# Up products of twelve MLP chunks in seven-product form, with the input's block sums streamed from memory

## The chip, the cores and the metric

The kernel runs on one core of a Trainium2 chip. The metric is the device time of one execution in microseconds, as the median of several runs; smaller is better. The engines named below are TensorE (PE, its weight loads PEld), VectorE (DVE), ScalarE (ACT), GpSimd (POOL) and SyncE (SP), which issues nearly all DMAs. Each engine executes its own instructions in the order in which they are written and waits for the others through semaphores.

## The reference, cut to what matters

Two layers of an encoder work on 1152 tokens (1024 of a prompt, 128 of running streams) of width 1024. The first mixes by a gated linear recurrence, the second by differential attention; each ends in an MLP with a squared rectifier and 4096 hidden channels. The change concerns the MLPs alone.

```python
def sqrelu_mlp(x, w_up, w_down):
    return jnp.square(jax.nn.relu(x @ w_up)) @ w_down
...
        x = layer_norm(DEEPNORM_ALPHA * x + mix.astype(x.dtype), ln_g[layer, 0], ln_b[layer, 0])
        x = layer_norm(DEEPNORM_ALPHA * x + sqrelu_mlp(x, w_up[layer], w_down[layer]).astype(x.dtype),
                       ln_g[layer, 1], ln_b[layer, 1])
```

## The kernel before

**Precision.** Every fp32 factor of a large product is held as a high part rounded to the matrix engine's fp32r type and a low part, the rest. A product takes three passes (`PASSES`: high-high, high-low, low-high). For weights ScalarE makes the high part (a copy from `raw` to `wsplit[:, slot, 0]`), GpSimd the low part (a "split", a subtraction, to `wsplit[:, slot, 1]`); for activations ScalarE and VectorE do the same. `raw` and `wsplit` have four slots of 128 x 1024.

**An MLP** goes through eight chunks of 512 hidden channels. Tokens are nine tiles of 128: eight of the prompt, the ninth holds the sample streams. The input of the MLP lies transposed in SBUF with its high and low parts (`xt`).

*Up, all chunks* (`up`, `quarter_cols`, L1757): for each of 4 blocks of 128 hidden channels and each of 3 groups of 384 tokens, 8 x 3 matmuls of 384 columns into one PSUM bank. VectorE rectifies the bank into `hsq` (L2719), ScalarE squares it into `Hq`, and the sample's part into `Hs`.

*Down, first and last chunk* (`down`): plain products, 12 matmuls of 512 columns per tile and half of the output; VectorE adds each to the residual `X`. Those of chunk 0 (L1955) also wait for the four splits of its down weights.

*Down, the six middle chunks* (`factored`, a loop of six): the hidden block (512 channels by 1024 tokens, as 2 x 2 quarters) and the weight quarters are combined so that seven products of 24 matmuls (`DOWN`, D0 to D6 here, "W0" to "W6" in the code) replace eight. GpSimd makes four sums of weight quarters in `raw` (T1 to T4, L1059), the sums of hidden quarters in `Z` and `Hq` (L1062) and the splits (L1055). ScalarE makes high parts of weights (L1448) and of hidden sums (`hu`, L1451), VectorE their low parts (`hidden_low`, L2726), and VectorE adds the products to the residual (`added`, L2736), two tiles at a time. The sample's products go by themselves (L2058) into a bank that `sample_added` frees (L2741).

**Order.** No scheduler is at work: each engine's order is the order of the code, and lists (`SUMS`, `HIGHS`, `LOWS`, `BANKS`, `EMPTIED`) turn it into semaphore counts. On GpSimd the order in a middle chunk is W0, T1, W1, T2, a hidden sum, W2, a hidden sum, W3, hidden sums 2, the sample's, T3, hidden sums 3 and 4, W4, W5, T4, W6, and then the four splits of the next chunk's up weights. SyncE loads each weight quarter when its `raw` slot is free. Around chunk 0 (`after_norm`) the norm, the transposes and the first up products interleave; the last transposes of the input come some 20 us before chunk 0's down part.

Of the kernel before, what the change touches and what calls it, by code (L numbers as in the profile page):

```python
# [8 lines left out]
ALU = mybir.AluOpType  # L9
# [70 lines left out]
def encoder_step(nc, x_prompt, x_sample, state_gla, cache_k, cache_v, w_in, w_gate, b_gate, g_norm_a,  # L80
# [21 lines left out]
    XTT = at("xt_tiles", O_XT, [P, TILES, 2, KT, P], F32R)  # L102
    cst = at("cst", O_C, [P, C_END])
# [34 lines left out]
    Hs12U = at("Hs12U", O_E + 7168, [P, 2, 2, P], F32R)  # L138

# [103 lines left out]
    o_scr = nc.dram_tensor("o_scr", (TILES, P, D), F32, kind="Internal").ap()  # L243
    kv_dst = [[k_prompt[0].rearrange("(t p) h c d -> t p (h c d)", p=P)[t] for t in range(PT)]
# [28 lines left out]
    gl_lo = sem("gl_lo")  # L273
# [2747 lines left out]
```

## Time and profile before

| | us |
|---|---|
| median of 3 runs | 2867.1 (2866.39 to 2867.31) |
| profiled execution | 2865.13 |
| its span, first to last instruction | 2863.2 |
| TensorE busy | 2792.9 (98%) |
| VectorE / ScalarE / GpSimd busy | 1471.8 / 928.8 / 1221.1 |
| mean granted TensorE clock | 0.993 of full speed |

The two MLPs fill about 590 to 1240 us and 2110 to 2780 us of the span. Busy times of TensorE are the union of overlapping matmuls whose ends are modelled, so the pace of a row of matmuls is read from starts, not from the duration of one. A row of the timeline gives the start, the length, the engine, the line of the kernel, the operation, the output and inputs, the shape and the count, and in brackets how long the engine had been idle and who released it.

### The profile page before, as it was taken

Reading aid. Unit: us, or ns where it says so; the run is one execution under the profiler, and the core shown is the slowest. Engines: PE = TensorE matmul, PEld = TensorE weight load, DVE = VectorE, ACT = ScalarE, POOL = GpSimd, SP = SyncE. Lnnn points to the kernel's source line nnn. Section 1 sums busy time; section 2 is a strip of 40 time slices with the busy share of each in tenths; the row PEclk is TensorE's granted clock in tenths of the full one; section 3 lists DMA queues with packets and bytes.
Section 4 is the critical chain, followed back from the end, with each engine's and each line's share of the span. In section 5 each row is a group of like instructions: output and inputs, shape, how many; then the busy total and the mean of one; then the engine's idle time right before and its main releaser. Section 6 shows DMA issues by size and latency. Waiting matters only on the chain. (4 is left out here: it accounts for less than half of the span.)

```text
span 2863.2 us, 41149 instructions
## 1 busy us (share of the span) xinstructions
PE 2792.9 (98%) x15356; PEld 2475.8 (86%) x15356; DVE 1471.8 (51%) x2232; ACT 928.8 (32%) x1870; POOL 1221.1 (43%) x1135
## 2 busy tenths in 40 slices
PE   8999999999999999999999999998999999999997
PEld 8878777899889998998888788877899899989996
DVE  2155855642664356538412577754452553465347
ACT  2153251231223222323101288753241232222232
POOL 2111161532665455625212177742342554555534
PEclk9999999999999999999999999999999999999998
DMA  4111225110210122121242445384111201211021
GB/s 135 60 30 48 84 90 207 58 37 23 59 52 13 52 59 59 28 75 37 78 131 89 141 129 161 99 344 184 52 52 30 59 24 35 59 59 37 22 74 67
DMA packets 207284, 223.94 MB, mean 78 GB/s; under 512 B 42912, under 2 KB 151712, under 8 KB 207152
## 3 DMA queue, kind: packets, MB, share of 16 engines
q1 hardware_dynamic: 207152, 222.16, 24.2%
q8 instruction: 85, 1.39, 0.2%
q14 instruction: 47, 0.39, 0.0%
HBM read 184.90 MB, written 37.22 MB: 78 GB/s over the span
## 5 line engine op out<-in xcount | busy, mean ns | idle before, releaser
L1757 PE MATMUL ps<-xt,wsplit 128*128 128x384 f32 x5184 | 904.6, 335 | 1.4 <-DVE xt L2315 1.4
L1757 PEld LDWEIGHTS ps<-xt,wsplit 128*128 128x128 f32 x5184 | 899.1, 188 | 3.0 <-DVE xt L2315 1.7
L952 POOL TENSOR_TENSOR wsplit<-raw,wsplit 128x1024 fp32r<-128x1024 f32 x140 | 336.9, 2412 | 852.9 <-ACT wsplit L1253 794.6
L1774 PE MATMUL ps<-wsplit,xt 128*128 128x512 f32 x2160 | 497.0, 391 | 0.0
L1774 PEld LDWEIGHTS ps<-wsplit,xt 128*128 128x128 f32 x2160 | 404.2, 188 | 89.3 <-issue 6.5
L2082 PE MATMUL ps<-wsplit,hu 128*128 128x512 f32 x2016 | 465.3, 391 | 0.0
L2082 PEld LDWEIGHTS ps<-wsplit,hu 128*128 128x128 f32 x2016 | 377.5, 188 | 80.8 <-DVE x_res L2741 3.2
L2719 DVE TENSOR_SCALAR hsq<-ps 128x384 f32<-128x384 f32 x144 | 80.3, 558 | 476.8 <-PE ps L1757 476.8
L1253 ACT ACTIVATE wsplit<-raw 128x1024 fp32r<-128x1024 f32 x136 | 142.5, 1056 | 517.5 <-PE ps L1774 192.3
L1055 POOL TENSOR_TENSOR wsplit<-raw,wsplit 128x1024 fp32r<-128x1024 f32 x84 | 207.5, 2476 | 222.3 <-ACT wsplit L1448 222.3
L2736 DVE TENSOR_TENSOR x_res<-x_res,ps 128x1024 f32<-128x1024 f32 x168 | 199.8, 1211 | 49.5 <-PE ps L2082 46.1
L1955 PE MATMUL ps<-wsplit,hT 128*128 128x512 f32 x864 | 197.5, 390 | 0.0
L1955 PEld LDWEIGHTS ps<-wsplit,hT 128*128 128x128 f32 x864 | 162.0, 188 | 33.3
L1442 ACT ACTIVATE Hq<-hsq 128x384 f32<-128x384 f32 x96 | 50.5, 526 | 284.0 <-DVE hsq L2719 284.0
L1059 POOL TENSOR_TENSOR raw<-raw 128x1024 f32<-128x1024 f32 x48 | 136.5, 2844 | 0.0
L1133 POOL TENSOR_TENSOR stats<-stats,cst 128x1 f32<-128x1 f32 x160 | 97.5, 609 | 90.7 <-ACT PR L1624 83.1
L2726 DVE TENSOR_TENSOR hu<-Hq,hu 128x512 fp32r<-128x512 f32 x96 | 122.0, 1299 | 5.4 <-DVE hsq L2719 5.4
L1448 ACT ACTIVATE wsplit<-raw 128x1024 fp32r<-128x1024 f32 x84 | 88.2, 1050 | 105.2 <-POOL raw L1059 105.2
L2547 DVE SCALAR_TENSOR_TENSOR x_res<-x_res,ps 128x512 f32<-128x512 f32 x72 | 49.1, 685 | 134.7 <-PE ps L1955 69.9
L2726 DVE TENSOR_TENSOR hu<-Z,hu 128x512 fp32r<-128x512 f32 x72 | 111.2, 1558 | 7.5 <-ACT hu L1451 3.4
L2878 DVE TENSOR_REDUCE stats<-ps 128x1 f32<-128x256 f32 (+7 forms) x128 | 93.8, 752 | 38.1 <-PE ps L2151 37.2
L1624 ACT ACTIVATE PR<-ps,stats 128x256 f32<-128x256 f32 (+7 forms) x128 | 94.9, 743 | 42.3 <-DVE stats L2878 41.3
(226 smaller groups left out, 3554.0 us busy)
## 6 DMA issues: line engine op xcount, KB each, us to landing
raw<-in_w_up SPq DMA_DIRECT2D x64, 512.0 KB, 4.3
raw<-in_w_down SPq DMA_DIRECT2D x64, 512.0 KB, 3.7
Kc<-in_cache_k SPq DMA_DIRECT2D x7, 2048.0 KB, 11.8
Vc<-in_cache_v SPq DMA_DIRECT2D x7, 2048.0 KB, 9.7
raw<-in_w_in_a SPq DMA_DIRECT2D x24, 512.0 KB, 3.8
out<-kvs SPq DMA_DIRECT2D x36, 256.0 KB, 2.0
raw<-in_w_kv SPq DMA_DIRECT2D x16, 512.0 KB, 4.7
kqd<-out SPq DMA_DIRECT2D x64, 128.0 KB, 2.7
```

The source lines that it names most:

```text
L952: nc.gpsimd.tensor_tensor(wsplit[:, slot, 1, :], raw[:, slot, :], wsplit[:, slot, 0, :].bitcast(F32), ALU.subtract).then_inc(lo_done, 1)
L1055: nc.gpsimd.tensor_tensor(wsplit[:, W_SLOT[j], 1, :], raw[:, w_part(j), :], wsplit[:, W_SLOT[j], 0, :].bitcast(F32), ALU.subtract).then_in ...
L1059: nc.gpsimd.tensor_tensor(raw[:, out, :], raw[:, a, :], raw[:, b, :], ALU.subtract).then_inc(sums_made, 1)
L1133: ins = fn(*a)
L1253: nc.scalar.activation(wsplit[:, slot, 0, :], raw[:, slot, :], ACT.Copy).then_inc(hi_done, 1)
L1624: nc.scalar.activation(PR[:, s % 4, c, 0:w], ps[:, 2 * c:2 * c + 2, :].rearrange("p a n -> p (a n)")[:, 0:w], ACT.Exp, bias=mx[:, s % 2, c ...
L1757: last = nc.tensor.matmul(ps[0:M, b, 0:GW], st, xt[:, ng, c, k, :], start=(k == 0 and i == 0), stop=(k == KT - 1 and i == 2))
L1774: last = nc.tensor.matmul(ps[:, u % 6, :], tile_of(xt, a, 2 * j + k, grp * GROUP + t), wsplit[:, (g + j) % 4, c, k * 512:(k + 1) * 512], s ...
L1955: last = nc.tensor.matmul(ps[:, (v + t) % 6, :], hT[:, a, 2 * kp + k, tok:tok + P], wsplit[:, q, b, k * 512:(k + 1) * 512], start=(kp == 0 ...
L2082: last = nc.tensor.matmul(ps[:, bank + t, :], HU[j % 3][:, a, kt, t * P:(t + 1) * P], wsplit[:, W_SLOT[j], b, kt * 512:(kt + 1) * 512], st ...
L2726: nc.vector.tensor_tensor(HU[j % 3][:, 1, kt, :], h_part(j, kt), HU[j % 3][:, 0, kt, :].bitcast(F32), ALU.subtract).then_inc(lows_made, 1)
L2736: nc.vector.tensor_tensor(x, x, ps[:, bank + t:bank + t + 2, :], ALU.add).then_inc(part_free, 2)
```

## The change

In the six middle chunks of both MLPs the up products, too, become seven products (`UP`, U0 to U6) of four k-blocks x two channel blocks x three passes, each matmul 512 prompt tokens wide. U1, U3 and U5 read blocks of the input itself; U0, U2, U4 and U6 read sums of input blocks ("terms" 0 to 3). These sums are made once per layer while chunk 0's down part runs: GpSimd adds high and low parts of the input and forms four sums for each of four k-blocks (`input_sums`), ScalarE and VectorE split them (`input_high`, `input_low`, two buffers `TU`), SyncE stores them to `t_scr`. In every middle chunk SyncE loads the terms back (`terms_in`, four loads of 512 KB per term) into the place of a quarter of the input (tiles 4 to 7, k-blocks 0 to 3), which is stored beforehand (`b12_scr`) and put back before the last chunk.

The weights' sums S1 to S4 for the up part are GpSimd's work as T1 to T4 are, with seven more splits. The sample's tile is the stationary operand of 48 matmuls of 256 columns per chunk (`sample_term`), whose result is squared and then transposed by four matmuls. Products accumulate in PSUM over several U, and VectorE adds banks into the hidden quarters 22, 12 and 21 in `Hq` (`quarter`); quarter 11 is rectified by ScalarE from PSUM. The last chunk's up weights come in quarters of another layout (`U_LAST`). The lists of the order are made anew (`SUMS`, `MADE` in place of `HIGHS`, `FULL` in place of `BANKS`). The first of the six middle chunks stands outside the loop. Cut to its core:

```diff
+    UP = [(0, None, 4, True), (None, (0, 0), 0, True), (1, None, 6, True), (None, (4, 4), 4, False),
+          (2, None, 6, False), (None, (0, 4), 0, False), (3, None, 6, False)]
+    U_SLOT = (0, 1, 2, 3, 0, 1, 2)
+    U_RAW = (3, 0, 0, 3, 0, 2, 1)
...
+    X_TERMS = {0: (0, 1, True), 1: (0, 0, True), 5: (1, 0, False), 6: (2, 1, False)}
+    X_BANK, TURN_BANK = 2, 3
...
+        def terms_in(lay, d, n, xm):
+
+            for a in range(4):
+                if n and a < 3:
+                    sp.wait_ge(terms_used, 12 * d + (12 * NST * lay + 3 * (n - 1) + a + 1))
+                elif n:
+                    sp.wait_ge(part_full, so_far(lay, d, FULL, ("u", 2 * n - 2, 1)))
+                sp.dma_start(term_slot(xm, a).bitcast(F32), t_scr[n, a]).then_inc(slot_in[a], 16)
...
+                terms_in(lay, d, 0, xm)
+            terms_in(lay, d, 1, xm)
+            terms_in(lay, d, 2, xm)
+            down_quarter(0, "U4")
+            down_quarter(3, "U3")
+            down_quarter(2, "U5")
+            down_quarter(1, "U6")
+            terms_in(lay, d, 3, xm)
+            for q, what in ((3, "T3"), (1, "D4"), (0, "T4"), (2, "D6")):
+                sp.wait_ge(sums_made, so_far(lay, d, SUMS, what))
+                up_quarter(q, up)
...
+            for i in range(UNITS - 1):
+                if i in (0, 4):
+                    for q in (i // 2, i // 2 + 1):
+                        sp.wait_ge(lo_done, g + 4 + q + 1)
+                        up_quarter(q, up_quarters(lay, 0, 1))
+                kt, n = i // 4, UNIT_T[i % 4]
+                sp.wait_ge(lows_made, units_so_far(lay, LOWS, i + 1))
+                sp.dma_start(t_scr[n, kt], TU[:, i % 2].bitcast(F32)).then_inc(scratch_out[i % 2], 16)
+                if i == 12:
+                    sp.wait_ge(scratch_out[0], stored + 16 * 7)
+                    sp.wait_ge(input_saved, 16 * (lay + 1))
+                    sp.wait_ge(lows_made, units_so_far(lay, LOWS, 14))
+                    sp.wait_ge(t_full, TU_UP[lay] + 12)
+                    terms_in(lay, 0, 0, xm)
...
+                first_weights(lay, d)
+            unit(lay, d, "U", 1)
+            summed("U1")
+            weights(0, 3, 0)
+            unit(lay, d, "U", 2)
+            pool.wait_ge(raw_in[2], 16 * (loads - 1))
+            weights(3, 2, 0)
+            unit(lay, d, "U", 3)
+            summed("U2")
+            weights(0, 0, 1)
+            unit(lay, d, "U", 4)
+            unit(lay, d, "U", 5)
+            unit(lay, d, "U", 6)
+            pool.wait_ge(raw_in[0], 16 * loads)
+            unit(lay, d, "D", 0)
             pool.wait_ge(raw_in[1], 16 * loads)
             weights(0, 1, 0)
-            unit(1)
+            unit(lay, d, "D", 1)
             pool.wait_ge(raw_in[3], 16 * loads)
             weights(0, 3, 0)
-            pool.wait_ge(up_sq, 12 * d + (12 + UPS * lay + 9))
-            hidden(Z[:, 0, :], Hq[:, 0, 512:1024], Hq[:, 2, 512:1024], ALU.add)
-            unit(2)
-            pool.wait_ge(up_sq, 12 * d + (12 + UPS * lay + 12))
-            hidden(Z[:, 1, :], Hq[:, 1, 512:1024], Hq[:, 3, 512:1024], ALU.add)
-            unit(3)
+            for kt in range(2):
+                made(("q22", kt))
...
+            made("sample")
             hidden(hs12[:], Hs[:, 0:2, :], Hs[:, 2:4, :], ALU.add)
             weights(1, 1, 3)
+            made(("q21", 1))
             for kt in range(2):
...
+
+            def joined(i, t, ks):
+                nc.gpsimd.tensor_tensor(TB[:, i, :].rearrange("p (t n) -> p t n", n=P), xm[:, t:t + 4, 0, ks, :].bitcast(F32),
+                                        xm[:, t:t + 4, 1, ks, :].bitcast(F32), ALU.add).then_inc(sums_made, 1)
+
...
+                    if kt:
+                        pool.wait_ge(lows_made, units_so_far(lay, LOWS, 4 * kt - 4 + split))
+                    joined(i, t, ks)
+                step(0, 1, 0, 8 * kt + 2)
+                step(1, 1, 3, 8 * kt + 5)
+                step(3, 3, 0, 8 * kt + 6)
+                step(2, 2, 3, 8 * kt + 7)
+
+        def sample_difference(lay):
...
-            for j in range(4, 8):
+            pool.wait_ge(t_free, max(e[0] for e in after_norm(lay) if e[1] == "tr") + 1)
+            input_sums(lay, (0,))
+            for j in (4, 5):
                 split_lo(g + j)
-            for j in range(8, 12):
+            input_sums(lay, (1,))
+            for j in (6, 7):
                 split_lo(g + j)
-            with pool.Fori(0, NST) as d:
+            input_sums(lay, (2, 3))
+            sample_difference(lay)
+            first_weights(lay, 0)
...
+            weights(lay, d, "D", 2)
+            for kt in range(2):
+                summed((1, kt))
+                hidden(1, kt)
+            used_up("turned")
+            nc.scalar.activation(Hs[:].rearrange("p k n -> p (k n)"), ps[:, TURN_BANK, :], ACT.Copy).then_inc(scalar_made, 1)
+            made("sample")
+            nc.scalar.activation(HsU[:, 0], Hs[:], ACT.Copy).then_inc(scalar_made, 1)
+            positive(21, 6)
+            square(21)
             act.wait_ge(raw_in[3], loads)
-            act.wait_ge(t_full, turns + 12)
-            weights(3)
-            summed((1, 1))
...
+                act.wait_ge(sums_made, units_so_far(lay, SUMS, 8 * (i // 4) + 4 + i % 4 + 1))
+                if i >= 2:
+                    act.wait_ge(scratch_out[i % 2], 16 * (TILES + 8 * lay + i // 2))
+                nc.scalar.activation(TU[:, i % 2, 0, :], TB[:, (0, 1, 3, 2)[i % 4], :], ACT.Copy).then_inc(scalar_made, 1)
...
+                for j, (term, source, bank, begins) in enumerate(UP):
+                    pe.wait_ge(sums_made, so_far(lay, d, SUMS, f"U{j}"))
+                    if j == 6:
+                        sample_term(6)
+                    for kt in range(4):
...
+                dve.wait_ge(scalar_made, units_so_far(lay, MADE, i + 1))
+                if i < UNITS - 1:
+                    nc.vector.tensor_tensor(TU[:, i % 2, 1, :], TB[:, (0, 1, 3, 2)[i % 4], :], TU[:, i % 2, 0, :].bitcast(F32),
+                                            ALU.subtract).then_inc(lows_made, 1)
...
             def downs(c, scale=None):
                 for v, (nh, t) in enumerate((nh, t) for nh in range(2) for t in range(TILES)):
                     residual(2 * TILES * c + (GU_MLP[lay] + v), t, nh, scale, bank=v % 6)
+                    if v:
+                        input_low(v - 1)
...
+                def quarter(q, m, j, copied=None):
+
+                    h = h_quarter(q, m)
+                    a = h if copied is None else h_quarter(21, m)
+                    filled(("u", j, m))
+                    nc.vector.tensor_tensor(h, a, ps[:, UP[j][2] + m, :], ALU.add).then_inc(part_free, 1)
...
+                for j in range(2):
+                    for kt in range(2):
+                        hidden_low(j, kt)
+                for m in range(2):
+                    quarter(21, m, 6)
                 sample_low(0, HsU, Hs)
```

On GpSimd the entry into the first MLP, where the split of a weight quarter is `wsplit<-raw,wsplit`: before, the eight splits of chunk 0's down and chunk 1's up weights follow the norm directly.

```order
L1014 TENSOR_TENSOR stats<-stats,cst 128x1 x3
L1025 TENSOR_TENSOR x_res<-x_res,lng 128x1024 x3
L952 TENSOR_TENSOR wsplit<-raw,wsplit 128x1024 x8
L1100 UNCONDITIONAL_BRANCH
L1100 ISA
```

Now the sums of the input (`tb`) stand between the norm, the two pairs of splits and the first up weights.

```order
L1147 TENSOR_TENSOR x_res<-x_res,lng 128x1024 x3
L1248 TENSOR_TENSOR tb<-xm_57 128x512 x4
L1253 TENSOR_TENSOR tb<-tb 128x512 x4
L1074 TENSOR_TENSOR wsplit<-raw,wsplit 128x1024 x2
L1248 TENSOR_TENSOR tb<-xm_57 128x512 x4
L1253 TENSOR_TENSOR tb<-tb 128x512 x4
L1074 TENSOR_TENSOR wsplit<-raw,wsplit 128x1024 x2
L1248 TENSOR_TENSOR tb<-xm_57 128x512 x4
L1253 TENSOR_TENSOR tb<-tb 128x512 x4
```

The splits of down quarters 2 and 3 (the second pair) moved behind sixteen sums.

On SyncE at the same place, from chunk 0's down weights on, now:

```order
L793 DMA raw<-in_w_down 128x2x512 x4
L846 DMA b_scr<-xm_57 1024x1x512
L804 DMA raw<-in_w_up 128x4x256 x2
L855 DMA t_scr<-tu 128x1024 x4
L804 DMA raw<-in_w_up 128x4x256 x2
L855 DMA t_scr<-tu 128x1024 x9
L813 DMA xm_57<-t_scr 128x2x512 x4
L855 DMA t_scr<-tu 128x1024 x3
```

The stores of the units (`t_scr<-tu`) share the queue with two pairs of up quarters and with the four loads of term 0; before, weight loads alone stood here.

On ScalarE in the first of the middle chunks, from the rectified products of U5 to the copies of hidden 2 (`hu_81`, `hu_82`, `hu_83` are the three buffers of hidden high parts), now:

```order
L1655 ACTIVATE Hq<-ps 128x512 x2
L1703 ACTIVATE hsm<-ps 128x512
L1663 ACTIVATE Hq<-Hq 128x512 x2
L1706 ACTIVATE hsm<-hsm 128x512
L1666 ACTIVATE hu_81<-Hq 128x512 x2
L1619 ACTIVATE wsplit<-raw 128x1024
L1666 ACTIVATE hu_82<-Z 128x512 x2
L1717 ACTIVATE Hs<-ps 128x512
L1719 ACTIVATE HsU<-Hs 128x512
L1658 ACTIVATE Hq<-Hq 128x512 x2
L1663 ACTIVATE Hq<-Hq 128x512 x2
L1619 ACTIVATE wsplit<-raw 128x1024
L1666 ACTIVATE hu_83<-Z 128x512 x2
```

The last row but one is the high part of D3's weights; it stands behind the rectified and squared quarter 21. Before, the same piece read:

```order
L1445 ACTIVATE Hs<-hsq 128x128
L1478 ACTIVATE HsU<-Hs 128x512
L1480 REGISTER_ALU
L1448 ACTIVATE wsplit<-raw 128x1024
L1433 REGISTER_ALU
L1451 ACTIVATE hu_80<-Z 128x512
```

There the last square and the sample's copy were all that stood ahead of D3's weights.

On GpSimd in the same chunk, around the splits of D2 and D3 (the row of two):

```order
L1180 TENSOR_TENSOR raw<-raw 128x1024
L1192 TENSOR_TENSOR Z<-Hq 128x512 x2
L1176 TENSOR_TENSOR wsplit<-raw,wsplit 128x1024 x2
L1192 TENSOR_TENSOR Z<-Z,Hq 128x512 x2
L1192 TENSOR_TENSOR hs_85<-Hs 128x256
L1180 TENSOR_TENSOR raw<-raw 128x1024
L1192 TENSOR_TENSOR Z<-Hq,Z 128x512 x2
```

Before, the first hidden sum stood ahead of W2 and the second between W2 and W3; what follows W3 stands as it did.

## Rows read from the trace of the kernel before

**Rows 1.** Page, engines' busy time: us, share of the span, instructions.

```profile
PE 2792.9 (98%) x15356; PEld 2475.8 (86%) x15356; DVE 1471.8 (51%) x2232; ACT 928.8 (32%) x1870; POOL 1221.1 (43%) x1135
```

**Rows 2.** Waits from 700 to 1200: line waited for; us in total, times, longest.

```profile
PEld ps L2082 <- DVE x_res L2741: 1.3, 5, 0.3
```

**Rows 3.** Timeline, a middle chunk: VectorE's first rectified blocks, and the next chunk's first.

```profile
761.61 0.56 DVE L2719 TENSOR_SCALAR hsq<-ps 128x384 f32<-128x384 f32 x1 [2.89 <-PE ps L1757]
...
765.77 0.56 DVE L2719 TENSOR_SCALAR hsq<-ps 128x384 f32<-128x384 f32 x1 [3.60 <-PE ps L1757]
...
855.29 0.56 DVE L2719 TENSOR_SCALAR hsq<-ps 128x384 f32<-128x384 f32 x1 [2.89 <-PE ps L1757]
```

**Rows 4.** Timeline, TensorE: transposes, a row of 512-column matmuls, a 256-column one.

```profile
571.83 2.78 PE L1747 MATMUL ps<-cst,x_res 128*128 128x128 f32 x24
...
814.01 21.92 PE L2082 MATMUL ps<-wsplit,hu 128*128 128x512 f32 x96
...
1760.40 0.28 PE L2149 MATMUL ps<-KD,QS 128*128 128x256 f32 x1
1760.52 0.23 PE L2151 MATMUL ps<-mrow 128*128 128x128 f32 x1
```

**Rows 5.** Groups by shape, 700 to 1200: busy us, mean ns; idle before, releaser.

```profile
L1055 POOL TENSOR_TENSOR wsplit<-raw,wsplit 128x1024 fp32r<-128x1024 f32 x37 | 91.3, 2473 | 91.0 <-ACT wsplit L1448 91.0
L1059 POOL TENSOR_TENSOR raw<-raw 128x1024 f32<-128x1024 f32 x21 | 59.7, 2844 | 0.0
L1448 ACT ACTIVATE wsplit<-raw 128x1024 fp32r<-128x1024 f32 x39 | 40.9, 1049 | 46.3 <-POOL raw L1059 46.3
...
L1451 ACT ACTIVATE hu<-Z 128x512 fp32r<-128x512 f32 x36 | 22.6, 627 | 33.5 <-POOL Z L1062 33.5
...
L1062 POOL TENSOR_TENSOR Z<-Z,Hq 128x512 f32<-128x512 f32 x12 | 18.0, 1520 | 0.0
L1062 POOL TENSOR_TENSOR Z<-Hq 128x512 f32<-128x512 f32 x12 | 15.5, 1293 | 87.8 <-ACT Hs L1445 87.8
...
L2741 DVE TENSOR_TENSOR x_res<-x_res,ps 128x512 f32<-128x512 f32 x16 | 10.4, 674 | 0.0
```

**Rows 6.** Timeline of that chunk: lows of hidden sums beside an idle, and a busy, GpSimd.

```profile
803.99 0.69 DVE L2726 TENSOR_TENSOR hu<-Z,hu 128x512 fp32r<-128x512 f32 x1 [0.23 <-DVE hsq L2719]
...
810.27 2.48 POOL L1055 TENSOR_TENSOR wsplit<-raw,wsplit 128x1024 fp32r<-128x1024 f32 x1 [0.32 <-ACT wsplit L1448]
810.74 2.55 DVE L2726 TENSOR_TENSOR hu<-Z,hu 128x512 fp32r<-128x512 f32 x1 [0.25 <-ACT hu L1451]
```

**Rows 7.** Timeline, chunk 0 of the first MLP.

```profile
593.58 3.68 DVE L2315 TENSOR_TENSOR xt<-ps,xt 128x512 fp32r<-128x512 f32 x6
...
614.53 49.16 PE L1955 MATMUL ps<-wsplit,hT 128*128 128x512 f32 x216
...
617.51 2.39 POOL L952 TENSOR_TENSOR wsplit<-raw,wsplit 128x1024 fp32r<-128x1024 f32 x1 [1.75 <-ACT wsplit L1253]
...
620.21 0.69 DVE L2547 SCALAR_TENSOR_TENSOR x_res<-x_res,ps 128x512 f32<-128x512 f32 x1 [3.14 <-PE ps L1955]
...
663.53 26.71 PE L1757 MATMUL ps<-xt,wsplit 128*128 128x384 f32 x153
```

**Rows 8.** DMA issues: count, KB each, median us from issue to landing.

```profile
raw<-in_w_up SPq DMA_DIRECT2D x64, 512.0 KB, 4.3
Kc<-in_cache_k SPq DMA_DIRECT2D x7, 2048.0 KB, 11.8
q_scr<-qst SPq DMA_DIRECT2D x16, 512.0 KB, 2.6
...
Ss<-in_state_gla SPq DMA_DIRECT2D x8, 512.0 KB, 7.4
```

**Rows 9.** Timeline, TensorE after a wait; then the stretch 411 to 414 (granted clock: 0.53).

```profile
411.22 1.19 PE L1901 MATMUL ps<-vO,attS 128*128 128x256 f32 x2 [2.27 <-issue]
...
411.00:414.00 3.00, 2.78 (x7) 2.28 (x8) 2.39 (x3) 2.50 (x5) 0.00 (x0) 0.53 0.24 67
```

More of the change, by code:

```diff
@@ new lines, in encoder_step, with so_far, units_so_far @@
+    UNIT_T = (0, 2, 1, 3)
+    def so_far(lay, d, order, what, back=0):
+        before = POOL_UNITS if order is SUMS else UNITS if order in (MADE, LOWS) else 0
+        return len(order) * d + (len(order) * NST * lay + before * (lay + 1) + order.index(what) + 1 - back * len(order))
+    def units_so_far(lay, order, n):
+        return len(order) * NST * lay + (POOL_UNITS if order is SUMS else UNITS) * lay + n
+    SLOT_LOADS = [16 * (4 * NST + (i == 0)) for i in range(4)]
+    CACHE_LOADS = [16 * (STREAMS // 2 + (3 if i % 2 == 0 else 0)) for i in range(4)]
@@ L1061, in hidden, with weights, first_weights, factored @@
+        def weights(out, a, b, op=ALU.subtract):
+            nc.gpsimd.tensor_tensor(raw[:, out, :], raw[:, a, :], raw[:, b, :], op).then_inc(sums_made, 1)
+        def first_weights(lay, d):
+            for q in (1, 3):
+                pool.wait_ge(raw_in[q], 16 * (2 * d + (G_MLP[lay] // 4 + 3)))
+            weights(3, 1, 3, ALU.add)
+            unit(lay, d, "U", 0)
+        def factored(lay, d, first=False):
+            loads = 2 * d + (G_MLP[lay] // 4 + 4)
             def hidden(out, a, b, op):
@@ L1471, in factored @@
-            weights(2)
-            square(9)
-            summed((1, 0))
-            hidden(1, 0)
-            for k in range(10, 12):
-                square(k)
-            act.wait_ge(up_sq, done + 12)
-            nc.scalar.activation(HsU[:, 0], Hs[:], ACT.Copy).then_inc(highs_made, 1)
+            if not first:
+                first_weights(lay, d)
+            act.wait_ge(raw_in[0], 16 * (2 * d + (g // 4 + 3)))
+            slot_free(1, (5, DOWN[5][2][-1]))
+            weights(lay, d, "U", 1)
@@ L1528, in mlp @@
+            for m in range(4):
+                for ng in range(NG):
+                    hidden(12 * c + (UPS * lay + 3 * m + ng), m, ng, (3 * m + ng) % 2)
+                if m % 2:
+                    for j in (m - 1, m):
+                        split_hi_of(j, 2 * c + (g // 4 + 2), QUARTER_FREE[g + 8 * c + j])
             norm(2 * lay + 1, 0)
@@ L2055, in sample @@
+                made("qx")
+                for k in range(4):
+                    last = nc.tensor.transpose(ps[:, TURN_BANK, k * P:(k + 1) * P], hsm[:, k * P:(k + 1) * P], ident)
+                last.then_inc(part_full, 1)
                 def sample(bank, terms):
```

507 lines of the change are left out of this document (341 added, 166 removed).

## The prediction, made before the changed kernel ran

> **What bounds the kernel now.** The page first: TensorE is busy for 98% of the span, every other engine for 51% or less [rows 1]. The waits of five steady MLP chunks come next: of TensorE they hold 1.3 us in 500, a weight load that waited for VectorE's residual add [rows 2]. So a middle chunk lasts as long as its matmuls. In the timeline the first rectified block of a chunk recurs after 93.68 us (855.29 - 761.61), and two up blocks of 24 matmuls lie 4.16 us apart [rows 3]: twelve blocks take 49.9 us, the factored down part the other 43.8. Matmuls taken away save their time only if nothing else comes to end last; so I price the matmuls first, and then look for what is late.
>
> **Matmuls.** A 384-column matmul costs 4.16 / 24 = 0.1733 us. Of the 512-column ones 96 take 21.92 us with one pipeline drain, 0.2266 each [rows 4]. The new up part has 7 products x 24 = 168 of 512 columns (38.1 us), 4 sample terms x 12 = 48 of 256 columns, and 4 transposes. The line through 384 and 512 gives 0.120 us for 256 columns; in the attention part a 256-column one is followed after 0.12 (1760.40 to 1760.52) [rows 4]. 48 x 0.12 = 5.8. A transpose takes 2.78 / 24 = 0.116 [rows 4], four 0.5. Sum 44.3 instead of 49.9: 5.6 us less per chunk, 67 in twelve. If a 256-column matmul cost as much as a 384-column one, 5.8 would be 8.3, and the gain 3.1 per chunk: that end I keep for the range.
>
> The Trainium skill, page "TensorE: Matmul & The Clock Gate", section "Back-to-back issue gap", gives an isolated warm matmul N/2.4 + 2.5 ns (and 131 ns for 512 columns in a stream). That would be 162.5 ns for 384 columns and 215.8 for 512, where the rows have 173.3 and 226.6; the rows decide. By the page the up part would shrink from 46.8 to 42.0 us, 4.8 per chunk, and the sum would end 10 us later.
>
> **The other engines in a chunk.** GpSimd gets 14 splits instead of 11 and eight weight sums instead of four; with a split at 2.47, a sum at 2.84 and a hidden sum at 1.3 to 1.5 [rows 5] that is some 34.6 + 22.7 + 12.5 = 70 us of 88. As a sum it fits. Its order does not. From U0's first matmul at 0 the products end at: U0 5.4, its sample term 6.9, U1 12.3 (13.8), U2 19.2, U3 24.6, U4 30.1, U5 35.5, the two sample terms 38.4, U6 43.8; D0 starts at 44.3 and D2 at 56.5. Up to U6 the weights are early: for U4, say, GpSimd ends at about 17 and TensorE asks at 24.6.
>
> Then the walk, with ScalarE's 1024-wide copy at 1.05, its 512-wide one at 0.62, and a VectorE add of 512 from PSUM at 0.67 [rows 5]. ScalarE goes on from 38.6: sample rectified, three squares, two copies of hidden 0, then D2's high part until 43.4, hidden 1 until 44.7. GpSimd splits D2 from 43.5 to 46.0. VectorE's two lows of hidden 1 come into that split. What this means stands in [rows 6]: such a low took 0.69 us with GpSimd idle, and 2.55 when it began in a split; it ended 0.54 after the split did (813.29 to 812.75). So the lows end at 47.2, and only behind them, in VectorE's order, come U6's two adds: 48.6. Rectify, square (four times 0.62) and D3's high part on ScalarE: 51.6. GpSimd waits all this time at D3's split, with hidden 2 queued behind it: split 54.1, hidden 2 at 55.5 and 57.0, ScalarE's copy 56.1, VectorE's low locked out until 57.4. D2 is 0.9 late. The delay is handed on, since T3 and hidden 3 stand behind on GpSimd: hidden 3 is there at 62, its low at 64 to 64.3 where TensorE would start D3 at 62.9: 1.2 late. D4's low waits out D4's split: 0.6. The sample's low waits out T4, and the add that frees the sample's bank follows it: 1.3. Sum 4.0 us per chunk; D6 may add up to 1, as the next chunk's S1 and U0 are now GpSimd's work when D5's and D6's lows run. The ends: 0 if lows were never locked out (then D3's high part comes 2 us sooner, and every later step has slack), and 6.5 if each of these five waits comes out at a whole split more in two of them. I take 4.0, the walk by [rows 6]: 48 us in twelve chunks.
>
> The Trainium skill has a rule for it, on the page "SBUF — State Buffer", section "SBUF: two separate sides": VectorE, in an operation with two SBUF inputs, and GpSimd share a pair of ports under an exclusive lock, held for a whole instruction. The 2.55 us agree. By that rule the sum is the one below; with lows at 0.69 throughout it would be 48 us less, which is the first rival.
>
> **The entry into each MLP.** This is new work, and TensorE has nothing of its own to hide it behind but chunk 0's down part, 49.0 us long: with 0 at its start (614.53) the next ups began at 49.0 [rows 7]. Sixteen units go round: GpSimd sum, ScalarE high, VectorE low, store; VectorE's low i stands behind residual i+1, and there are two buffers and four sums' room. GpSimd may start at -17.2 (593.58 + 3.68), and its eight operations of 1.3 take 10.4. The first residual ends at 6.4 [rows 7], low 0 at 8.4, low 3 at 16.6; GpSimd's second set needs low 3 for its third sum and ends at 25. Only then come the splits of down quarters 2 and 3, at 27.4 and 29.8: before, the second of them was made at 3 to 5.4 (617.51) [rows 7]. TensorE asks for the first at 108 x 0.2266 = 24.5 and stands still for 2.9. SyncE, in its order, loads two up quarters after those splits and only then stores unit 4: landed at about 34, with 2.6 us for a store of 512 KB and 4.3 for a load ahead of it [rows 8]. Behind it come low 7 at 36.8, the third set's low 11 at 48.8, low 13 at 56.0. Unit 12's store is awaited by SyncE itself, which then issues four loads of 512 KB before unit 13's store; eight such loads in a row landed after 7.4 in the median [rows 8], so the store is in at 62 to 66. ScalarE's unit 15 waits for it, and U0's high copy (1.05) and split (2.45) stand behind that: U0 starts at 67 to 70 instead of 49.0, 18 to 21 later. I take 20 us per layer. Ends: 11, if store and loads don't queue and no low is locked out, and 28, if each turn of the two buffers costs a load's time.
>
> TensorE idles some 15 us there. After a wait of 2.27 us that ended at 411.22 the granted clock was 0.53 from 411 to 414, near the 1.2 GHz level [rows 9]. 0.47 of 3 us is 1.4 us lost; I take 1.5 per layer (0 to 3).
>
> **Hidden, so at nothing.** The streamed sums: a slot is free 1.4 us into U0 and read 12.4 later at the soonest; a load takes 4.3, 7.4 in a crowd [rows 8]. SyncE's weight loads wait behind these issues, but are wanted 8 us or more after. The 2 MB that bring the input back before the last chunk are issued after D6's split, some 12 us before that chunk; 2 MB took 11.8 [rows 8]: 0, at most 3 per layer. The last chunk's own splits come as early as before.
>
> **Sum.** 2865.1 (the profiled execution) - 67 + 48 + 40 + 3 = 2889. The median of the runs, 2867.1, is 2.0 above the profiled one, so on that scale 2891 us, 0.8% slower. The break-even is 12 s + 2 e + 3 = 67, with s the late time per chunk and e the entry: with e = 20, s = 2.0.
>
> **Rivals.**
> *The walk is too dark, and it is faster.* VectorE's lows slip in between GpSimd's operations, D3's high part comes in time: s below 1, and the entry 14 to 16 because stores don't queue behind loads. 2867 - 67 + 12 + 30 + 3 = 2845. For it: GpSimd's sum leaves 18 us free per chunk; low i mostly meets an operation of 1.3, not 2.8. Against: D3's split stands ahead of hidden 2 in the order, whatever the lock. It decides from 12 s + 2 e = 58 downward. Chance 0.25.
> *It comes out even.* s 2.5 and e 15: 2867 - 67 + 30 + 30 + 3 = 2863. Chance 0.12.
> *The streams come late.* Three products per chunk (U2, U4, U6) wait 2 us each if a load takes 11 us amid 12.6 MB per chunk (143 GB/s): 72 more, 2963. Against: the rows have 4.3 and, in a crowd, 7.4 [rows 8]. Chance 0.03.
> *The forecast,* slower by late operands and the entry: chance 0.60.
>
> **Range.** About 0.2% (5.7 us) is what a measurement of this kernel can tell from no change. Slower 0.63, same 0.12, faster 0.25. From 2845 (the middle of the faster case) to 2925 (s 5.5, e 27: 2867 - 67 + 66 + 54 + 3 = 2923).
>
> **What would show it.** Matmuls: 12 blocks of ups give way to seven products of 5.4 us, with the 256-column ones 0.12 apart. Late operands: TensorE waits in the chunk for VectorE's lows before D2, D3 and D4 and for a residual add before the sample product; period 92 us against 93.7. If the period is 88 to 89, s is wrong, and the kernel is faster. Entry: a gap of 13 to 20 us on TensorE ahead of the first factored chunk of each layer, its clock low after; SyncE's store of unit 13 behind four loads. If that gap is under 8, e is wrong. A 256-column pace over 0.15 would make the first term wrong.

## The result and the profile after

| | before | changed |
|---|---|---|
| median of the runs, us | 2866.7 (2865.9 to 2867.3, 4 runs) | 2920.7 (2917.2 to 2923.4, 4 runs) |
| ratio, 95% interval | | 1.019 (1.017 to 1.0205) |
| profiled execution, us (span) | 2865.13 (2863.2) | 2922.71 (2920.9) |
| TensorE / GpSimd busy, us | 2792.9 / 1221.1 | 2755.5 / 1506.7 |
| mean granted TensorE clock | 0.993 | 0.981 |

The changed kernel is slower by 54 us; the forecast was slower by 24 (2891). The page's engine line of the kernel after, which answers to [rows 1]:

```profile
PE 2755.5 (94%) x14540; PEld 2334.9 (80%) x14540; DVE 1512.3 (52%) x2242; ACT 1042.2 (36%) x2000; POOL 1506.7 (52%) x1289
```

TensorE is busy 37 us less and idle 95 us more. The waits of TensorE over the whole span (line waited for; us in total, times, longest) say for whom; in the five chunks of [rows 2] there was next to nothing:

```profile
PE ps L2374 <- POOL wsplit L1176: 43.9, 2, 23.0
PE ps L2416 <- DVE x_res L3086: 28.0, 12, 2.7
...
PE ps L2392 <- DVE x_res L3081: 7.9, 12, 0.8
...
PE ps L2416 <- DVE hu L3071: 2.7, 8, 0.6
```

The first is the entry, once per layer: TensorE waits for U0's split. The second occurs in each of the twelve chunks: a matmul of the down part (L2416) waits for VectorE's add of the sample's product (L3086), which frees a bank. The timeline of TensorE shows both (start, length, operation):

```profile
618.28 24.68 PE L2215 MATMUL ps<-wsplit,hT 128*128 128x512 f32 x108
645.74 26.39 PE L2215 MATMUL ps<-wsplit,hT 128*128 128x512 f32 x108 [2.77 <-POOL wsplit L1074]
693.01 8.13 PE L2374 MATMUL ps<-xm,wsplit 128*128 128x512 f32 x24 [20.89 <-POOL wsplit L1176]
...
788.20 5.60 PE L2374 MATMUL ps<-xm,wsplit 128*128 128x512 f32 x24
793.64 1.60 PE L2351 MATMUL ps<-wsplit,xm 128*128 128x256 f32 x12
795.07 5.63 PE L2374 MATMUL ps<-xm,wsplit 128*128 128x512 f32 x24
...
832.46 5.74 PE L2416 MATMUL ps<-wsplit,hu 128*128 128x512 f32 x24
...
867.01 1.52 PE L2416 MATMUL ps<-wsplit,hu 128*128 128x512 f32 x6
871.24 11.46 PE L2416 MATMUL ps<-wsplit,hu 128*128 128x512 f32 x42 [2.71 <-DVE x_res L3086]
882.54 5.60 PE L2374 MATMUL ps<-xm,wsplit 128*128 128x512 f32 x24
```

Chunk 0's down part begins at 618.28, U0 at 693.01: 74.7 us later, where 49.0 stood in [rows 7]. In the second middle chunk the up part takes 44.3 us (788.20 to 832.46), as forecast, with the twelve 256-column matmuls 1.43 us long (793.64 to 795.07), 0.119 each. But the down part, whose matmuls the change left alone, takes 50.1 us (832.46 to 882.54) instead of 43.7. The matmuls' gain is given back here.

Where the down part loses it can be read off the starts of its 192 matmuls: each stretch's length, less 0.2266 us for every matmul. Means of the twelve chunks, in us, worked out so from the traces of the kernels (the last four columns are experiments 1, 2, 6 and 8, below). The rows for D3, D4 and the sample product hold what is lost ahead of that product; the row for D5 holds what is lost from its start to that of D6:

| lost at | before | changed | sum waits | adds first | chunk edits | all but T3 |
|---|---|---|---|---|---|---|
| D3 | 0.00 | 0.43 | 0.47 | 0.46 | 0.00 | 0.53 |
| D4 | 0.00 | 0.34 | 0.34 | 0.34 | 0.79 | 0.34 |
| sample product | 0.00 | 0.98 | 0.97 | 0.98 | 0.13 | 0.17 |
| D5, up to D6 | 0.17 | **3.40** | 0.80 | 0.00 | 0.36 | 0.12 |
| others | 0.04 | 0.56 | 0.55 | 0.55 | 0.53 | 0.54 |
| down part in all | 43.73 | 49.22 | 46.65 | 45.84 | 45.32 | 45.20 |

D2, for which the walk had 0.9, is never late. D5 is where it goes wrong. The same place in the timeline, now with VectorE and GpSimd:

```profile
862.57 2.40 POOL L1176 TENSOR_TENSOR wsplit<-raw,wsplit 128x1024 fp32r<-128x1024 f32 x1 [1.25 <-ACT wsplit L1619]
...
863.79 4.54 DVE L3071 TENSOR_TENSOR hu<-Hq,hu 128x512 fp32r<-128x512 f32 x2
...
864.93 2.86 POOL L1180 TENSOR_TENSOR raw<-raw 128x1024 f32<-128x1024 f32 x1
...
868.25 2.34 DVE L3081 TENSOR_TENSOR x_res<-x_res,ps 128x1024 f32<-128x1024 f32 x2
...
870.51 1.27 DVE L3086 TENSOR_TENSOR x_res<-x_res,ps 128x512 f32<-128x512 f32 x2
```

The two lows for D5 (L3071) take 4.54 us, because GpSimd goes from W6's split (862.57) straight on to the next chunk's S1 (864.93 to 867.79), its new work. D4's adds and only then the sample's (L3086) follow on VectorE.

After that wait the clock is low in some chunks. Stretches of TensorE (us, busy time of PE, PEld, DVE, ACT, POOL, then granted clock, DMA share, GB/s):

```profile
864.00:867.00 3.00, 3.00 (x14) 2.45 (x14) 3.00 (x2) 0.00 (x0) 3.00 (x2) 1.00 0.43 109
...
871.20:874.00 2.80, 2.76 (x9) 2.19 (x10) 1.79 (x3) 0.00 (x0) 0.18 (x1) 0.70 1.00 386
```

Ten chunks have this wait of 2.7 us. In five of them some of the matmuls that follow stand 0.43 us apart, near the 1.2 GHz level (about eight in four of the chunks, thirteen in the fifth): 9.4 us in all beyond what the other five lost.

The entry, rows of SyncE (SPq), ScalarE and GpSimd between 676 and 691:

```profile
677.30 2.54 SPq L813 DMA_DIRECT2D xm<-t_scr  x4
...
679.88 9.83 SPq L855 DMA_DIRECT2D t_scr<-tu  x3
...
681.64 2.34 POOL L1180 TENSOR_TENSOR raw<-raw 128x1024 f32<-128x1024 f32 x1
688.00 0.63 ACT L1763 ACTIVATE tu<-tb 128x512 fp32r<-128x512 f32 x1 [10.01 <-DMA t_scr<-tu]
...
690.18 4.91 POOL L1176 TENSOR_TENSOR wsplit<-raw,wsplit 128x1024 fp32r<-128x1024 f32 x2 [6.20 <-ACT wsplit L1619]
```

As forecast, the store of unit 13 (679.88) stands behind four loads (677.30), and ScalarE waits 10 us for it with U0's high part queued behind.

### The profile page after: what moved, and what is told of

Read it like the earlier page. It is cut to its first block and busy times, and to the rows that moved or that the text cites. A ratio compares the mean times of both kernels' runs of the same rounds, so it can differ in the third digit from the quotient of the medians.

```text
span 2920.9 us, 40158 instructions
## 1 busy us (share of the span) xinstructions
PE 2755.5 (94%) x14540; PEld 2334.9 (80%) x14540; DVE 1512.3 (52%) x2242; ACT 1042.2 (36%) x2000; POOL 1506.7 (52%) x1289
## 5 line engine op out<-in xcount | busy, mean ns | idle before, releaser
L1176 POOL TENSOR_TENSOR wsplit<-raw,wsplit 128x1024 fp32r<-128x1024 f32 x168 | 408.9, 2441 | 317.3 <-ACT wsplit L1619 317.3
L1074 POOL TENSOR_TENSOR wsplit<-raw,wsplit 128x1024 fp32r<-128x1024 f32 x84 | 203.9, 2435 | 621.9 <-ACT wsplit L1443 562.6
L2416 PE MATMUL ps<-wsplit,hu 128*128 128x512 f32 x2016 | 484.5, 398 | 31.8 <-DVE x_res L3086 28.0
L2374 PE MATMUL ps<-xm,wsplit 128*128 128x512 f32 x2016 | 471.1, 393 | 43.9 <-POOL wsplit L1176 43.9
L2416 PEld LDWEIGHTS ps<-wsplit,hu 128*128 128x128 f32 x2016 | 380.6, 191 | 127.0 <-DVE x_res L3086 33.0
L2374 PEld LDWEIGHTS ps<-xm,wsplit 128*128 128x128 f32 x2016 | 379.7, 190 | 122.5 <-issue 44.7
L1619 ACT ACTIVATE wsplit<-raw 128x1024 fp32r<-128x1024 f32 x168 | 177.2, 1056 | 525.9 <-POOL raw L1180 330.7
L1180 POOL TENSOR_TENSOR raw<-raw 128x1024 f32<-128x1024 f32 x96 | 245.5, 2557 | 6.7 <-DMA raw<-in_w_down 5.8
L3067 DVE TENSOR_TENSOR Hq<-Hq,ps 128x512 f32<-128x512 f32 x120 | 79.9, 685 | 302.9 <-ACT Hq L1684 171.0
L3071 DVE TENSOR_TENSOR hu<-Hq,hu 128x512 fp32r<-128x512 f32 x96 | 148.6, 1586 | 123.9 <-ACT hu L1666 123.9
L1443 ACT ACTIVATE wsplit<-raw 128x1024 fp32r<-128x1024 f32 x80 | 84.0, 1055 | 272.4 <-PE ps L2034 192.3
L3071 DVE TENSOR_TENSOR hu<-Z,hu 128x512 fp32r<-128x512 f32 x72 | 95.0, 1333 | 50.2 <-ACT hu L1666 47.7
L2017 PE MATMUL ps<-xt,wsplit 128*128 128x384 f32 x576 | 103.6, 339 | 1.4 <-DVE xt L2651 1.4
L2308 PE MATMUL ps<-xm,wsplit 128*128 128x384 f32 x576 | 100.4, 334 | 3.1 <-DVEq L3128 3.1
```

What stands on the lines that cost most here:

```text
L1074: nc.gpsimd.tensor_tensor(wsplit[:, slot, 1, :], raw[:, slot, :], wsplit[:, slot, 0, :].bitcast(F32), ALU.subtract).then_inc(lo_done, 1)
L1176: nc.gpsimd.tensor_tensor(wsplit[:, slot, 1, :], raw[:, src, :], wsplit[:, slot, 0, :].bitcast(F32), ALU.subtract).then_inc(sums_made, 1)
L1180: nc.gpsimd.tensor_tensor(raw[:, out, :], raw[:, a, :], raw[:, b, :], op).then_inc(sums_made, 1)
L1619: nc.scalar.activation(wsplit[:, slot, 0, :], raw[:, src, :], ACT.Copy).then_inc(scalar_made, 1)
L2017: last = nc.tensor.matmul(ps[0:M, b, 0:GW], st, mv, start=(k == 0 and i == 0), stop=(k == KT - 1 and i == 2))
L2308: last = nc.tensor.matmul(ps[:, b, 0:GW], w[:, a, :], xt[:, GROUP * ng:GROUP * (ng + 1), b2, k, :], start=(k == 0 and i == 0), stop=(k == ...
```

## Experiments

**1. The sum of the next chunk waits for D5's lows.** GpSimd, ahead of S1:

```diff
             if not first:
+                pool.wait_ge(lows_made, so_far(lay, d, LOWS, (5, 1), 1))
                 first_weights(lay, d)
```

> Changed kernel, with one wait more: GpSimd's first weight sum of the next chunk (S1) waits until VectorE has made both lows for D5. Theory (the lock): S1 runs beside D5's second low, which then ends 2.0 us later, and the sample's adds stand behind it; TensorE's wait inside D5 falls from 2.9 to 0.7 us in ten of the twelve chunks, as it is in the two last chunks of a layer, which have no S1 behind them (0.64 and 0.68); the low clock after that wait goes too. The trace has 31 us above 0.8 per chunk there: 2921 falls to 2890, or to 2899 if half of the clock loss stays. Rival (VectorE's order alone: two lows and two adds of D4 ahead of the sample's adds are too much work in any case): the wait stays above 2 us, 2916 to 2921.

Measured: 2887.6 us (ratio to before 1.008, 1.0067 to 1.0094), 33 us less than the changed kernel. The lows, the adds and TensorE:

```profile
858.07 2.33 DVE L3072 TENSOR_TENSOR hu<-Hq,hu 128x512 fp32r<-128x512 f32 x2
...
860.33 2.34 DVE L3082 TENSOR_TENSOR x_res<-x_res,ps 128x1024 f32<-128x1024 f32 x2
...
860.65 2.40 POOL L1180 TENSOR_TENSOR raw<-raw 128x1024 f32<-128x1024 f32 x1 [1.40 <-DVE hu L3072]
...
862.59 1.27 DVE L3087 TENSOR_TENSOR x_res<-x_res,ps 128x512 f32<-128x512 f32 x2
...
863.32 6.88 PE L2417 MATMUL ps<-wsplit,hu 128*128 128x512 f32 x29 [0.51 <-DVE x_res L3087]
```

The same two lows take 2.33 us instead of 4.54 (the first still beside W6's split), TensorE waits 0.5 instead of 2.7, and the low clock is gone: D5 loses 0.7 to 0.85 in every chunk. VectorE's order is the same, so the rival that blamed the order alone falls. S1 beside the lows is the cause of 2.6 of the 3.40 us; the other 0.80 stay with VectorE's order as it is. The Trainium skill, page "SBUF — State Buffer", section "SBUF: two separate sides", has it as an exclusive lock on a shared pair of ports between GpSimd and a VectorE operation with two SBUF inputs; the 4.54 and 2.33 us agree.

**2. The sample's adds ahead of D5's second low.** VectorE alone (the list `EMPTIED` follows):

```diff
                 hidden_low(5, 0)
-                hidden_low(5, 1)
-                added(4)
                 sample_added(1, 1, 4)
                 sample_added(2, 0, 5)
+                hidden_low(5, 1)
+                added(4)
```

> Changed kernel, with VectorE's order changed at one place: the two adds of the sample's products stand behind D5's first low, ahead of its second low and of D4's adds. GpSimd's work is as it was. Both theories expect that the wait for the sample's banks inside D5 goes: 2921 falls by 31 to 40 us to 2881 to 2890. The lock theory expects D5's second low to come out just in time (868.7 where TensorE asks at 869.7 in the second chunk), with 0.5 us of wait at most. If the wait only moves to D5's second low, locked out by U0's split, some 2 us per chunk stay and the time is 2900 or more.

Measured: 2878.9 us (1.0046, 1.0032 to 1.006), 42 less than the changed kernel, 2 more than expected; D5 loses nothing. The wait can thus be had back from either side: by taking GpSimd off the lows, or by taking the adds out from behind them.

**3. The store of unit 13 ahead of the four loads** (SyncE):

```diff
-                if i == 12:
+                if i == 13:
                     sp.wait_ge(scratch_out[0], stored + 16 * 7)
...
                     terms_in(lay, 0, 0, xm)
```

> Changed kernel, with SyncE's order changed in the entry: the store of unit 13 stands ahead of the four loads of term 0, not behind them. Theory (the queue): unit 13 has landed at about 679 instead of 687.9, ScalarE's unit 15 follows at 679.2, U0's high part waits only for S1 (684.0), and U0 starts at 688 instead of 693.0: 5 us per layer, 2921 falls to 2911. Rival (the two buffers and the lows behind the residual adds set the end anyway): U0 starts within 1 us of where it did, 2919 to 2921.

Measured: 2909.8 us (1.0152, 1.0138 to 1.0166), 11 less. U0 starts 69.5 and 69.6 us after chunk 0's down part, not 74.7 and 75.2: 5.3 and 5.6 us per layer.

**4. All four splits ahead of the second set of input sums** (GpSimd):

```diff
-            for j in (4, 5):
+            for j in (4, 5, 6, 7):
                 split_lo(g + j)
-            input_sums(lay, (1,))
-            for j in (6, 7):
-                split_lo(g + j)
-            input_sums(lay, (2, 3))
+            input_sums(lay, (1, 2, 3))
```

> Changed kernel, with GpSimd's order changed in the entry: all four splits of chunk 0's down weights stand ahead of the second set of input sums. Theory (the order of GpSimd and SyncE): the 2.8 us stall in chunk 0's down part goes, SyncE issues its second pair of up quarters and the store of unit 4 some 8 us sooner (640.6 instead of 648.5), the ring of two buffers follows, and U0 starts at 683 to 686 instead of 693.0: 7 to 10 us per layer, 2921 falls to 2901 to 2907. Rival (each low stands behind a residual add, so TensorE's pace sets the ring): only the stall goes, in front of a wait that stays: U0 starts within 1 us of 693, 2919 to 2921.

Measured: 2902.9 us (1.0129, 1.0114 to 1.0145), 18 less. TensorE's timeline:

```profile
615.16 49.16 PE L2212 MATMUL ps<-wsplit,hT 128*128 128x512 f32 x216
680.45 8.05 PE L2371 MATMUL ps<-xm,wsplit 128*128 128x512 f32 x24 [16.12 <-POOL wsplit L1176]
```

The stall of 2.8 us is gone and U0 comes after 65.3 us, 9.4 sooner (64.9 and 10.4 in the second layer): more than the stall, so the ring of units did move with SyncE's stores. The nine stores from unit 4 on begin 22.3 us after chunk 0's down part instead of 30.2, first here and then in the changed kernel:

```profile
637.45 24.60 SPq L855 DMA_DIRECT2D t_scr<-tu  x9
```

```profile
648.47 26.52 SPq L855 DMA_DIRECT2D t_scr<-tu  x9
```

**5. The entry, both of these and sooner lows.** The edits of 3 and 4, and on VectorE:

```diff
+                input_low(0)
+                input_low(1)
                 for v, (nh, t) in enumerate((nh, t) for nh in range(2) for t in range(TILES)):
                     residual(2 * TILES * c + (GU_MLP[lay] + v), t, nh, scale, bank=v % 6)
-                    if v:
-                        input_low(v - 1)
+                    if v < UNITS - 2:
+                        input_low(v + 2)
```

> Changed kernel, the entry alone: the store of unit 13 ahead of the loads, all four splits ahead of the second set of sums, and VectorE's lows 0 and 1 ahead of the first residual add, low i + 2 (not i - 1) behind residual i. Theory (a ring of three orders, each of which held part of the gap): the first two give 5.3 and 9.7 us per layer as they did alone, and the sooner lows another 3 to 6: U0 starts 54 to 60 us after the start of chunk 0's down part instead of 74.7, and 2921 falls to 2878 to 2891. Rival (what one of them gains the next wait takes: the two buffers or the residual adds set the ring): U0 starts at 64 or later, 2900.

Measured: 2879.9 us (1.0053, 1.0039 to 1.0066), 41 less. U0 starts after 55.0 us in both layers: of the 25.7 and 26.2 us that the entry cost, 6.0 are left.

```profile
671.48 7.77 PE L2371 MATMUL ps<-xm,wsplit 128*128 128x512 f32 x24 [5.82 <-POOL wsplit L1176]
```

Only 3 and 4 were tried alone; if their 5.3 and 9.4 us add, 5 us are the sooner lows'.

**6. The chunk, with two moves more.** The edit of 2, and on VectorE and GpSimd:

```diff
-                sample_low(1, Hs12U, hs12)
                 added(3)
+                sample_low(1, Hs12U, hs12)
...
-            weights(1, 1, 3)
             made(("q21", 1))
             for kt in range(2):
                 pool.wait_ge(lows_made, so_far(lay, d, LOWS, (2, kt)))
                 hidden(Z[:, kt, :], Hq[:, 2 + kt, 0:512], Z[:, kt, :], ALU.subtract)
+            weights(1, 1, 3)
```

> Changed kernel, the chunk alone: the sample's adds between D5's lows, D3's adds ahead of the low of the sample's second factor, and GpSimd's T3 behind both sums of hidden 3 instead of ahead of them. What was left per chunk with the first of these: 0.5 us at D3, 0.34 at D4, 0.95 at the sample product, 0.15 and 0.13 elsewhere. Theory (each is VectorE's work behind a locked-out low): D3's and the sample product's parts fall below 0.2 each, 1.2 us in twelve chunks, 2879 falls to 2864, even with the kernel before. Rival (the wait for the sample product passes to its own low, locked out by T4 as it was): 2873 to 2879.

Measured: 2871.3 us (1.0018, 1.0009 to 1.0028), 7.6 less than with edit 2 alone: between the two expectations. In the table above ("chunk edits") the waits at D3 and at the sample product are gone as the theory said, 1.3 us, but 0.45 more is lost ahead of D4, and 0.36 ahead of D6. The lines of TensorE's waits say for whom, at D4 and at D6:

```profile
PE ps L2416 <- POOL wsplit L1176: 7.5, 12, 1.0
...
PE ps L2416 <- DVE hu L3071: 2.1, 8, 0.3
```

Ahead of D4 its split, which now stands behind the moved T3, comes last; ahead of D6 it is VectorE's lows. T3's place was not slack.

**7. All of it:** the edits of 5 and 6 together.

> Changed kernel with all edits of the entry and of the chunk. If they add up: 2921 - 42 (the sample's adds sooner, as measured alone) - 16 (two smaller moves, D4's wait and the sample product's) - 30 to 43 (entry) = 2820 to 2833, faster than the kernel before by 1.2 to 1.6%. If the entry's gains are hidden behind each other: 2845.

Measured: 2832.1 us, ratio to before 0.9883 (0.9868 to 0.9899). The parts add up: entry 41 and chunk 49 of 89.

**8. All of it, with T3 where it was.**

> All edits of the entry and of the chunk but one: T3 stays ahead of the sums of hidden 3 on GpSimd. With it moved, 1.45 us per chunk stayed late: 0.7 at D4 for the split of its weights, 0.45 at D6 and its end, 0.3 elsewhere. If T3's move only carried the wait from D3's lows on to D4's split, leaving it out gives 0.5 back at D3 and takes 0.4 off at D4 and 0.5 at D6: 2832 becomes 2826 to 2833. If the move was the gain of that pair of edits, it costs 0.5 to 1 us per chunk: 2838 to 2844.

Measured: 2829.8 us, ratio 0.9878 (0.9863 to 0.9893); column "all but T3" of the table. Against 7 that is 2 us, about what the runs scatter: T3's move carried a wait from D3 to D4 and D6. This version has the lowest time of all, 1.2% below the kernel before, though 7 and 10 lie within 3 us of it. Its engine line:

```profile
PE 2737.2 (97%) x14540; PEld 2325.6 (82%) x14540; DVE 1470.4 (52%) x2242; ACT 1043.6 (37%) x2000; POOL 1507.1 (53%) x1289
```

**9. S1 and U0's split ahead of the sums for the sample.** The edits of 7, and on GpSimd (the counts of the lists follow; on ScalarE U0's high part stands ahead of the sample's):

```diff
             input_sums(lay, (1, 2, 3))
-            sample_difference(lay)
             first_weights(lay, 0)
+            sample_difference(lay)
```

> All edits, and GpSimd's S1 and U0's split stand ahead of the three sums for the sample (on ScalarE U0's high part ahead of the sample's). With all edits TensorE still waited 5.8 us ahead of U0 and then took 7.8 us for U0 in place of 5.4. If those three sums (4.6 us) are what stands in front of it now, U0 starts at 50 to 51 us after the start of chunk 0's down part instead of 55.0: 2832 falls by 8 to 14 us, the larger if the low clock goes with the wait, to 2818 to 2824. If the four loads of term 0, issued at 44 us after that start, are what lands last, U0 starts at 53 or later: 2828.

Measured: 2839.5 us (0.991, 0.9897 to 0.9924), 7 us slower than 7, and not faster: neither expectation. U0 starts after 57.6 us instead of 55.0, though its split was done at 667.6. TensorE's waits, and the rows of GpSimd and VectorE (the first is U0's split):

```profile
PE ps L2383 <- DVE x_res L2892: 16.9, 2, 8.5
```

```profile
664.82 2.80 POOL L1188 TENSOR_TENSOR wsplit<-raw,wsplit 128x1024 fp32r<-128x1024 f32 x1 [1.18 <-ACT wsplit L1621]
...
670.13 1.26 POOL L1276 TENSOR_TENSOR tb<-tb 128x512 f32<-128x512 f32 x1
...
672.09 0.69 DVE L3029 TENSOR_TENSOR XsD<-tb,XsD 128x512 fp32r<-128x512 f32 x1 [6.10 <-ACT XsD L1771]
672.70 1.88 DVE L2892 SCALAR_TENSOR_TENSOR x_res<-x_res,ps 128x512 f32<-128x512 f32 x3
```

The sooner lows had put the sample's low three residual adds ahead of the end of VectorE's row. With the sample's sums made later, that low comes later, and the last three residual adds, whose banks TensorE waits for, stand behind it.

**10. That low behind the last residual add, T3 where it was.**

```diff
-                    if v < UNITS - 2:
+                    if v < UNITS - 3:
                         input_low(v + 2)
+                input_low(UNITS - 1)
```

> As the kernel with S1 and U0's split moved ahead, but VectorE's low for the sample stands behind the last residual add instead of three adds ahead of it, and T3 is left where it was. There TensorE waited 8.4 us for the residual adds of VectorE, which stood behind that low, and the low behind GpSimd's three sums. Theory (that one position took the whole gain): U0 follows its split, which ended at 667.6, at 50 to 51 us after the start of chunk 0's down part, and against the 2830 without these two edits the time falls by 8 to 13 us, to 2817 to 2822. If the loads of term 0 land last: U0 at 53 or later, 2826 or more.

Measured: 2831.5 us (0.9882, 0.9866 to 0.9899), no gain over the 2829.8 of 8. TensorE's timeline:

```profile
665.71 5.72 PE L2383 MATMUL ps<-xm,wsplit 128*128 128x512 f32 x24 [1.71 <-DVE x_res L2892]
...
673.46 5.74 PE L2383 MATMUL ps<-xm,wsplit 128*128 128x512 f32 x24 [0.59 <-POOL wsplit L1176]
...
690.12 18.21 PE L2383 MATMUL ps<-xm,wsplit 128*128 128x512 f32 x72 [4.02 <-DVE Hq L3079]
```

U0 does start after 50.9 us, as expected, and at full clock (5.7 us instead of 7.9). But the first chunk's up part now takes 51.2 us instead of 46.6: TensorE waits 4.0 us for VectorE's add L3079, which frees a bank. That add waits for ScalarE's copy L1689, and the copy stands on ScalarE behind a weight's high part that waits for GpSimd's sum:

```profile
687.71 1.06 ACT L1621 ACTIVATE wsplit<-raw 128x1024 fp32r<-128x1024 f32 x1 [4.82 <-POOL raw L1180]
688.67 1.07 ACT L1689 ACTIVATE Hq<-ps 128x512 f32<-128x512 f32 x2
...
689.28 2.48 DVE L3079 TENSOR_TENSOR Hq<-Hq,ps 128x512 f32<-128x512 f32 x4 [18.57 <-ACT Hq L1689]
```

So the sums, high parts and splits of U1 to U4 still go round GpSimd and ScalarE at their own pace. After the wait the clock is low again (0.51 from 691.2 to 694):

```profile
691.20:694.00 2.80, 2.80 (x9) 2.15 (x8) 0.56 (x1) 0.43 (x1) 2.80 (x3) 0.51 0.60 173
```

From the start of chunk 0's down part to D0 it is 102.0 us in 10 and 101.6 in 8 (103.2 and 101.8 in the second layer). The 4 us were taken at U0 and given back 24 us later.

## Why the prediction was right, and where it was wrong

Its direction, its likeliest case and its range held; the size did not: 54 us where it said 24. On the scale of the profiled execution its sum was 2889, and 2922.7 came: 33.6 us more. Term by term:

- **Matmuls,** forecast -67: right. Ten undisturbed up parts took 44.26 us, against 49.94 (93.68 less the 43.74 of the down part): -68 in twelve chunks. The 256-column pace was 0.119 for a forecast 0.120.
- **Late operands,** forecast 48 (4.0 per chunk): 66 (49.22 - 43.73 = 5.5). The walk went wrong both ways. Its named waits, D2, D3, D4 and the sample product, were forecast at 0.9, 1.2, 0.6 and 1.3 and came out at 0.0, 0.4, 0.3 and 1.0. The step that failed is the sentence "D6 may add up to 1, as the next chunk's S1 and U0 are now GpSimd's work when D5's and D6's lows run": the mechanism was named and then set at nothing in the sum. It cost 3.2 us more at D5 than before, 39 us in twelve chunks and more than the whole miss of 33.6; the named waits, 27 us below the sum, hid part of it. I had bounded it by the delay of a low, where what stood behind that low on VectorE decided: D4's adds and the sample's adds, which TensorE asked for 1.4 us into D5. Experiments 1 and 2 show it from both sides: without S1 beside the lows 2.6 of the 3.2 us go, and with the sample's adds ahead of the second low all of it. The two chunks that close the layers and have no S1 behind them lost only 0.8 there. The other 0.5 us per chunk lie in smaller pieces, half of it ahead of the last chunk.
- **The clock,** priced in the entry alone: it also fell after D5's wait in five chunks, 9.4 of those 66 us, and in the entry it cost 5.3 (U0's chunks 46.8 and 47.1 instead of 44.26) for a forecast 3.
- **The entry,** forecast 40 (20 per layer): 52 (74.7 and 75.2 less 49.0). The mechanism stood as told: the stall of 2.9 us was 2.8, unit 13's store stood behind four loads, U0's high part behind unit 15. The start of U0, set at 67 to 70 after the down part's start, was 75, so that the entry's 26 us lie near the end of 28 that I kept. The term that was too small is the landing of unit 13's store: 69.7 us after the down part's start (688.00 above), where the prediction had 62 to 66. Experiments 3, 4 and 5 price its pieces at 5, 9 and some 5 us per layer, and 6 remain.
- **Hidden parts:** right. No matmul of the middle chunks waited for a streamed term; the loads landed after 5.6 us in the median. The wait ahead of the last chunk, called 0 to 3 per layer, was 1.5, and for VectorE's last adds, not for the returning input; these 3 us are among the 66.
- The rest, some 2.5 us, lies outside the entry and the middle chunks: 3.3 us are lost in the kernel's first 22, where TensorE waited 2.5 us for the input's transfer instead of 1.2 in this one run, and some of them come back later.

The first rival ("the walk is too dark") was nearer to D2, D3 and D4 than the sum was, but it would not have won without D5's loss either: it had the entry at 14 to 16 us, which came out at 26, and experiment 2, where D5 loses nothing, still measured 2878.9. The bracket 0 to 6.5 for s held 5.5. The break-even also held: with experiment 8's s of 1.5 (45.20 - 43.73) and e of 6, the formula gives -67 + 18 + 12 + 3 = -34, and -35 was measured.

## What to carry to other kernels

When GpSimd is given more work, look for every VectorE operation with two SBUF inputs that will now run beside it, and price not that operation but the queue behind it on VectorE: here one more delayed low held up the add that frees a bank by some 2 us, in ten chunks of twelve, and the clock took another 1 us on the average. Where a form saves matmuls, walk the seam between one pass of the loop and the next as closely as the pass itself; the new work of the next pass begins there. An entry of many small units should have its stores ahead of its loads and its urgent splits ahead of its sums, and a gain at its end is worth only what the next operand allows.

## What the runs showed of the hardware

- A VectorE pair of lows took 2.33 us with one GpSimd operation beside its first half and 4.54 with one beside each half (experiment 1 and the changed kernel); an add from PSUM in the same place kept its length (2.34 for two of 1024 columns in both).
- In the changed kernel the granted clock went below full speed after waits of 2.7 us in five chunks of ten and not in the other five, and after the stall of 2.8 us in chunk 0's down part in the first layer (0.50 from 647 to 650) and not in the second (1.00 from 2195 to 2198). It stayed at full speed after the 1.7 us ahead of U0 in experiment 10 and after the waits of 0.6 to 0.8 us at the sample products. After 20.9 us of waiting it was 0.50 (the 1.2 GHz level) for the first 4 us of U0:

```profile
693.00:697.00 4.00, 3.99 (x10) 3.13 (x11) 0.00 (x0) 0.00 (x0) 3.92 (x2) 0.50 0.01 4
```

  After only 5.8 us of waiting (experiments 5, 7 and 8) U0 took 7.3 to 8.2 us, little less than the 8.1 and 8.4 of the changed kernel: the loss did not shrink with the wait as the wait itself did. After 1.7 us (experiment 10) it took 5.7.
